# Last expert's rows added by a selection product, the rest gathered in its last group, part of it on GpSimd

### Which function is being tuned?

```python
x = layer_norm(ALPHA * x + g1 * mix, ln_g[i, 0], ln_b[i, 0])
h = x * (1 + sc2) + sh2
logits = h @ w_router
top_logit, top_e = lax.top_k(logits, 2)
gates = softmax(top_logit)
# every expert works on the rows that were routed to it
y_e = (silu(rows @ w1[e]) * (rows @ w3[e])) @ w2[e]
ff = sum over a token's two choices of gate * its row of y_e
x = layer_norm(ALPHA * x + g2 * ff, ln_g[i, 1], ln_b[i, 1])
```

### What was edited?

- The residual rows (the first norm's scale and shift, row by row) are made by GpSimd during experts 0 to 3, from coefficient rows that ScalarE's queue writes to DRAM and a broadcast load brings back. g2 comes as a broadcast row too.
- The gathers are issued in the last expert's last group, as soon as the four weight slots under their targets are free. The rows of the last expert are zeros in what they fetch. The last expert's result is not stored.
- In that group ScalarE multiplies each tile's first choice by its gate. VectorE adds the second choice; for tiles 0 and 2 it also multiplies by g2 and adds the residual rows, for tiles 1 and 3 GpSimd does these two.
- VectorE builds a matrix that has a token's gate in the column of its row in the last expert; TensorE transposes it, and after the last down product it adds, in PSUM, the known part (by the identity) and this matrix times the last expert's result, which VectorE has multiplied by g2 on its way out of PSUM.
- The moments and the first step of the norm read PSUM. The last expert takes two tiles instead of one tile and a piece if it has over 128 rows.

```diff
-        LNR = put("lnr", [P, 2, D], F32, base)
-        G2R = put("g2r", [P, D], F32, base + 8192)
-        DG = put("dg", [P, KD, P], F32, base + 12288)
-        YG = [[put(f"yg{i}{c}", [P, D], F32, base + 16384 + 8192 * i + 4096 * c) for c in range(2)] for i in range(4)]
...
-        DGA = put("dga", [P, 8, P], F32, base + 69632)
...
+        NEWC = put("new_rows_coef", [P, 2, D], F32, r2 + 32768)
+        G2R = put("g2r", [P, D], F32, r2 + 32768)
+        PICK = put("pick", [P, 4, CAP], F32, r2 + 36864)
...
+        YG = [[put(f"yg{i}{c}", [P, D], F32, base + 8192 * i + 4096 * c) for c in range(2)] for i in range(4)]
+        LNR = put("lnr", [P, 2, D], F32, o_hi)
+        M = put("picked", [P, 2, T], F32, o_hi + 8192)
...
-            sp.wait_ge(ys_b, NE + 1)
-            store_pieces(sp, NE - 1, last_pieces)
-            last_used = t.n(("raw", WHERE[5][0]))
-            t.skip(("raw", WHERE[5][0]), -1)
+            for r in range(6):
+                raw_end[r] = t.n(("raw", r))
+                t.skip(("raw", r), -1)
+
+            def last_rows(n):
+                sp.dma_start(G2R[:], row_d[0:1, 2 * D:3 * D].partition_broadcast(P)).then_inc(g2_in, 16)
+                sp.wait_ge(up_done[0], n)
+                sp.dma_start(LNR[:], lnrow.rearrange("p (a n) -> p a n", a=2)).then_inc(lnr_in, 16)
+
+            sp.wait_ge(xt_full, 4 * NE)
+            last_rows(NE * GROUPS)
...
+            def next_rows(e):
                 pool.sem_inc(pool_turn, 1)
                 pool.dma_start(XG[:], rows(xg_d, e + 1)).then_inc(xg_in, 16)
+
+            def residual_rows(i):
+                pool.dma_start(NEWC[:], row_d[0:1, 0:2 * D].partition_broadcast(P).rearrange(
+                    "p o (a n) -> p (o a) n", a=2)).then_inc(coef_in, 16)
+                pool.wait_ge(coef_in, i * 16 + 16)
+                at = XR[:, i:i + 1, :]
+                pool.tensor_tensor(at, at, NEWC[:, 0:1, :], ALU.mult).then_inc(new_rows, 1)
+                pool.wait_ge(new_rows, i * 2 + 1)
+                pool.tensor_tensor(at, at, NEWC[:, 1:2, :], ALU.add).then_inc(new_rows, 1)
+                pool.wait_ge(new_rows, i * 2 + 2)
+
+            pool.wait_ge(rows_out, 32)
+            for e in range(NBLK):
+                pool.wait_ge(xt_full, e * 4 + 4)
+                residual_rows(e)
+                next_rows(e)
+                store(e, e + 1, True)
+            with pool.Fori(NBLK, NE - 1) as e:
+                pool.wait_ge(xt_full, e * 4 + 4)
+                next_rows(e)
                 store(e, e + 1, True)
             n_over = pool.value_load(RI[0:1, 12:13], min_val=0, max_val=MAX_OVER)
-            store(NE - 1, NE, False)
+
+            def gather():
+                for i in range(4):
+                    for c in range(2):
+                        pool.indirect_dma_start(YG[i][c][:, :], None, yg_d[:, :],
+                                                bass.IndirectOffsetOnAxis(ap=BACK[:, c, i:i + 1], axis=0)
+                                                ).then_inc(yg_in[i], 16)
+
+            def odd_rows(over=0):
+                pool.wait_ge(g2_in, 16 * (over + 1))
+                for j, i in enumerate((1, 3)):
+                    n = 2 * over + j + 1
+                    pool.wait_ge(both_ready, n)
+                    pool.tensor_tensor(YG[i][0][:], YG[i][0][:], G2R[:], ALU.mult).then_inc(scaled_rows, 1)
+                    pool.wait_ge(scaled_rows, n)
+                    pool.tensor_tensor(YG[i][0][:], YG[i][0][:], XR[:, i, :], ALU.add).then_inc(wp_ready, 1)
+
+            pool.wait_ge(back_ready, 1)
+            for r in range(4):
+                pool.wait_ge(raw_used[r], raw_end[r])
+            gather()
+            odd_rows()
...
+            def coefficient_rows():
+                to = row_d[0:1, :].rearrange("o (a k p) -> (o p) a k", a=3, p=P)
+                act.dma_start(to[:, 0:2, :], COEF[:, 3, 2:4, :],
+                              allow_slow_non_contiguous=True).then_inc(rows_out, 16)
+                act.dma_start(to[:, 2, :], MOD[:, 0, 88:96], allow_slow_non_contiguous=True).then_inc(rows_out, 16)
...
+            def first_choice(i, over=0):
+                act.wait_ge(yg_in[i], 32 * (over + 1))
+                act.activation(YG[i][0][:], YG[i][0][:], ACT.Copy, scale=GA[:, 0, i:i + 1]).then_inc(part_ready, 1)
+
+            def final_group():
+                silu(0)
+                first_choice(0)
+                hidden(0)
+                high(5)
+                silu(1)
+                first_choice(1)
+                hidden(1)
+                act.wait_ge(m_full, 1)
+                act.activation(M[:, 0, :], PS[:, 1, :], ACT.Copy)
+                act.activation(M[:, 1, :], PS[:, 3, :], ACT.Copy).then_inc(m_ready, 1)
+                first_choice(2)
+                first_choice(3)
...
             act.preload_act_table(ACT.Sqrt)
-            act.wait_ge(dg_ready, 1)
             for i in range(4):
-                for c in range(2):
-                    ins = act.activation(DGA[:, 2 * i + c, :], ident, ACT.Copy, scale=GA[:, c, i:i + 1])
-            ins.then_inc(dga_ready, 1)
-            act.wait_ge(g2_full, 1)
-            act.activation(G2R[:].rearrange("p (b n) -> p b n", b=2), PS[:, 4:6, :], ACT.Copy).then_inc(g2_ready, 1)
-            for i in range(4):
-                act.wait_ge(zf_ready, i + 1)
-                act.activation(JUNK[0][:], ZF[i][:], ACT.Copy, scale=1.0 / D, accum_out=ST[:, 0, i:i + 1]).then_inc(st_ready, 1)
-                act.activation(JUNK[1][:], ZF[i][:], ACT.Square, scale=D ** -0.5, accum_out=ST[:, 1, i:i + 1]).then_inc(st_ready, 1)
+                act.wait_ge(y_mixed, i + 1)
+                act.activation(wide_rows(JUNK[0][:]), mixed_banks(i), ACT.Copy, scale=1.0 / D,
+                               accum_out=ST[:, 0, i:i + 1]).then_inc(st_ready, 1)
+                act.activation(wide_rows(JUNK[1][:]), mixed_banks(i), ACT.Square, scale=D ** -0.5,
+                               accum_out=ST[:, 1, i:i + 1]).then_inc(st_ready, 1)
...
+            step(dve.tensor_scalar(RF[:, 7:8], RF[:, 7:8], float(P), float(T), ALU.is_gt, ALU.mult))
...
+            def pick_last():
+                step(dve.memset(ONE[:], 1.0))
+                step(dve.tensor_tensor_scan(IOTA[:], ONE[:], ONE[:], -1.0, ALU.mult, ALU.add))
+                for i in range(4):
+                    ins = dve.tensor_scalar(PICK[:, i, :], IOTA[:], POS_L[:, i:i + 1], GATE_L[:, i:i + 1],
+                                            ALU.is_equal, ALU.mult)
+                ins.then_inc(pick_ready, 1)
+
+            def known_rows(i, over=0):
+                dve.wait_ge(part_ready, 4 * over + i + 1)
+                step(dve.scalar_tensor_tensor(out=YG[i][0][:], in0=YG[i][1][:], scalar=GA[:, 1, i:i + 1], in1=YG[i][0][:],
+                                              op0=ALU.mult, op1=ALU.add))
+                dve.wait_ge(g2_in, 16 * (over + 1))
+                step(dve.tensor_tensor(YG[i][0][:], YG[i][0][:], G2R[:], ALU.mult))
+                dve.wait_ge(new_rows, 2 * NBLK)
+                dve.tensor_tensor(YG[i][0][:], YG[i][0][:], XR[:, i, :], ALU.add).then_inc(w_ready, 1)
+
+            def both_choices(i, over=0):
+                dve.wait_ge(part_ready, 4 * over + i + 1)
+                dve.scalar_tensor_tensor(out=YG[i][0][:], in0=YG[i][1][:], scalar=GA[:, 1, i:i + 1], in1=YG[i][0][:],
+                                         op0=ALU.mult, op1=ALU.add).then_inc(both_ready, 1)
+
+            def final_group():
+                pick_last()
+                low_part(4)
+                gated(0)
+                known_rows(0)
+                hidden(0)
+                gated(1)
+                low_part(5)
+                hidden(1)
+                both_choices(1)
+                dve.wait_ge(y_full, NE)
+                dve.wait_ge(ys_free, NE)
+                dve.tensor_tensor(wide_rows(YS[:, 0, :]), PS[:, 4:6, :], wide_rows(G2R[:]), ALU.mult).then_inc(ys_a, 1)
+                dve.tensor_tensor(wide_rows(YS[:, 1, :]), PS[:, 6:8, :], wide_rows(G2R[:]), ALU.mult).then_inc(ys_b, 1)
...
-            last_group(NE)
+            final_group()
+            both_choices(3)
+            known_rows(2)
...
-            for k in range(KD):
-
-                ins = dve.tensor_scalar(DG[:, k, :], ident, MOD[:, 0, 88 + k:89 + k], float(D), ALU.mult, ALU.mult)
-            ins.then_inc(dg_ready, 1)
-            dve.wait_ge(spread_full, 4)
-            for i in range(4):
-                ins = affine_tile(XR, i, 0, 2)
-            ins.then_inc(xr_ready, 1)
...
-            def mixed(i):
-                dve.wait_ge(y_mixed, i + 1)
-                b = (2 * i + 6) % 8
-                z = ZF[i][:].rearrange("p (b n) -> p b n", b=2)
-                fstep(dve.tensor_tensor(z, PS[:, b:b + 2, :], G2R[:].rearrange("p (b n) -> p b n", b=2), ALU.mult))
-                dve.tensor_tensor(ZF[i][:], ZF[i][:], XR[:, i, :], ALU.add).then_inc(zf_ready, 1)
...
```

(201 more changed lines are left out.)

14 lines of the change are left out of this document (7 added, 7 removed).

### Where does the old version spend its time?

How to read it: one execution, slowest core, us unless ns; L and a number is a source line. 1 busy time by engine, 2 the same in 40 slices (tenths; PEclk the granted TensorE clock), 3 DMA queues, 4 the chain that set the end, 5 groups by cost and what they waited for, 6 DMA issues and landing times.

```text
span 2228.5 us, 33544 instructions
## 1 busy us (share of the span) xinstructions
PE 2130.0 (96%) x12096; PEld 1699.8 (76%) x12097; DVE 1522.0 (68%) x1408; ACT 1137.2 (51%) x1293; POOL 368.4 (17%) x247
## 2 busy tenths in 40 slices
PE   6999999999999999699999999999999999999995
PEld 4866688888888888578777788888888887666883
DVE  3467766666677534589766544569999996555986
ACT  4146635222223522377655533457888875445772
POOL 0030005999990000100000000000000000000001
PEclk8999999999999999799999999999999999999998
DMA  8582023545442222499666854569999996557974
GB/s 324 203 300 79 2 97 132 188 171 207 170 189 95 76 94 114 155 373 374 270 250 241 319 200 177 184 232 402 350 409 375 385 366 251 210 210 274 374 279 159
DMA packets 78097, 515.86 MB, mean 231 GB/s; under 512 B 9008, under 2 KB 9264, under 8 KB 20944
## 3 DMA queue, kind: packets, MB, share of 16 engines
q1 hardware_dynamic: 61696, 442.85, 51.7%
q0 software_dynamic: 16336, 72.11, 8.6%
HBM read 482.41 MB, written 32.51 MB: 231 GB/s over the span
## 4 chain that ended last, share of the span: by engine, by line
PE 89%; DVE 5%; ACT 2%; DMA 2%; issue 2%; SPq 0%; POOL 0%; DVEq 0%; ACTq 0%; POOLq 0%
PE ps L1876 25%; PE ps L1878 25%; PE ps L1877 24%; PE ps L2252 3%; PE ps L2328 2%; PE ps L593 1%; PE ps L2318 1%; PE ps L626 1%; PE ps L637 1%; DVE lo L1212 1%; DMA raw_pair<-w_mod 1%; PE ps L1935 1%; DVE fl L1516 1%; PE ps L2054 1%; DVE nrm L557 0%
## 5 line engine op out<-in xcount | busy, mean ns | idle before, releaser
L1876 PE MATMUL ps<-ah,hi 128*128 128x512 f32 (+1 forms) x768 | 284.9, 371 | 5.8 <-DVE al L1377 2.4
L1877 PE MATMUL ps<-al,hi 128*128 128x512 f32 (+1 forms) x768 | 283.1, 369 | 0.0
L1878 PE MATMUL ps<-ah,lo 128*128 128x512 f32 (+1 forms) x768 | 283.0, 368 | 0.0
L1460 DVE TENSOR_TENSOR lo<-raw,hi 128x2048 fp32r<-128x2048 f32 x112 | 255.8, 2284 | 0.0
L1460 DVE TENSOR_TENSOR lob<-raw_pair,hib 128x2048 fp32r<-128x2048 f32 x112 | 251.8, 2283 | 3.4 <-DMA dispatched_x<-ht,di 3.0
L1460 DVE TENSOR_TENSOR loa<-raw_pair,hia 128x2048 fp32r<-128x2048 f32 x112 | 251.1, 2284 | 1.1 <-ACT hia L982 1.1
L1212 DVE TENSOR_TENSOR lo<-raw_pair,hi 128x2048 fp32r<-128x2048 f32 x59 | 193.2, 3278 | 76.7 <-ACT hi L871 74.4
L982 ACT ACTIVATE hia<-raw_pair 128x2048 fp32r<-128x2048 f32 x112 | 214.3, 1915 | 51.6 <-DMA raw_pair<-w_moe 51.6
L982 ACT ACTIVATE hi<-raw 128x2048 fp32r<-128x2048 f32 x112 | 214.8, 1918 | 10.7 <-DMA raw<-w_moe 10.7
L982 ACT ACTIVATE hib<-raw_pair 128x2048 fp32r<-128x2048 f32 x112 | 214.9, 1920 | 3.0 <-DMA raw_pair<-w_moe 3.0
L1876 PE MATMUL ps<-hib,xth 128*128 128x512 f32 x504 | 203.0, 403 | 5.2 <-issue 5.2
(11 more groups left out here) (315 smaller groups left out, 4040.9 us busy)
## 6 DMA issues: line engine op xcount, KB each, us to landing
raw_pair<-w_moe SPq DMA_DIRECT2D x224, 1024.0 KB, 6.0
raw<-w_moe SPq DMA_DIRECT2D x112, 1024.0 KB, 5.8
raw_pair<-w_pre SPq DMA_DIRECT2D x59, 1024.0 KB, 4.9
raw_pair<-w_mod SPq DMA_DIRECT2D x20, 1024.0 KB, 7.4
raw_pair<-w_mod POOLq DMA_DIRECT2D x14, 1024.0 KB, 5.1
rawm<-w_mod POOLq DMA_DIRECT2D x14, 1024.0 KB, 5.3
dispatched_x<-zt POOLq DMA_DIRECT2D x22, 512.0 KB, 10.8
xg<-dispatched_x POOLq DMA_DIRECT2D x8, 1024.0 KB, 11.6
```

Of the source, the lines that this page charges most:

```text
L1460: dve.tensor_tensor(LO_OF[j], raw8(r), HI_OF[j].bitcast(F32), ALU.subtract).then_inc(raw_used[r], 1)
L1876: pe.matmul(outp, wh, ah, start=first, stop=False, skip_group_check=True)
L1877: pe.matmul(outp, wh, al, start=False, stop=False, skip_group_check=True)
L1878: return pe.matmul(outp, wl, ah, start=False, stop=last, skip_group_check=True)
```

### How long did it take before?

| | |
|---|---|
| median time, three runs | 2230.75 us (2230.55 to 2233.11) |
| profiled execution, span | 2228.5 us |
| TensorE busy | 2130.0 us (96%) |
| VectorE busy | 1522.0 us (68%) |
| ScalarE busy | 1137.2 us (51%) |
| GpSimd busy | 368.4 us (17%) |
| DMA moved | 515.86 MB, mean 231 GB/s |

### Did it help?

The edit hardly moved the run time (+0.26%).

The changed kernel takes 2238.1 us, the median of eight runs (2233.74 to 2241.4), against 2230.65 us before (2228.98 to 2233.67). The ratio to before is 1.0026, with an interval of 1.0018 to 1.0035: slower, by a little over a quarter per cent.

The account below looks back on a forecast made before the run. The prediction took a serial tail of 47 us after the last expert's product as the bound. The new tail ends at 2209, 19 us less; 4 us of expert costs leave about 15 us gain: 2216 us, 8 in 10 between 2208 and 2223.

Parts of the forecast that it names:

- the small coefficient transfers and the added branches: In the experts: small coefficient transfers and added branches on TensorE, together with VectorE slowed by GpSimd's work, cost 4 us.
- GpSimd's residual rows: In experts 0 and 3: while GpSimd works, VectorE's 128x2048 pass takes 3.28 us instead of 2.28; counted within the 4 us.
- The last product 4.5 us later: Last group: gather's tile 0 handled before the hidden tile, with three 1.25 us VectorE passes; last product ends at about 2186.
- VectorE at its first norm step 29.8 us after the last group's first silu: Tail: after the last product VectorE has two PSUM passes, one for tile 3, three for tile 2, about 7.5 us, reaching 2193.5.
- A tile's period of 3.3 us: Tail: period falls from 5.3 us to about 3.3, set by ScalarE's moments and VectorE; four tiles bring VectorE to about 2206.
- 3 us for the last store: End of the tail: the last output transfer adds 3 us after VectorE's end at about 2206, giving 2209.
- The other side: Experts 0 to 3: GpSimd's passes and tiny transfers stall each by 5 us, last group waits longer: 2235 us; slower 0.02.

### Why was the prediction wrong?

The forecast was 2216 us, faster; measured were 2238.1 us, slower. Of the miss some 16.6 us lie in the experts and 5.7 in the tail. The main cause of the slowdown is the pair of transfers that write the coefficient rows to DRAM as 3072 single floats at the start of expert 0, together with GpSimd's residual rows in experts 0 to 3. Put alone into the old kernel, the transfers cost 10.9 us (2240.8 against 2229.9). Replaced by transfers of whole rows (with other numbers in them) in the changed kernel, they gave back 10.4 us; the residual rows left out gave back 11.7 us. With both out, and the gated hidden tile made first in the last group, the kernel took 2216.1 us. It leaves out the scale and shift of the residual rows, so it is no kernel to use. But its last group started 0.9 us earlier than in the old kernel, counted from expert 0, where the changed kernel's starts 20.6 us later.

- **The step that failed: "the small coefficient transfers and the added branches" with GpSimd's passes at 4 us in all.** It measured 20.6 us. The forecast called the transfers small and had no row for them. Their price is in pieces: they held ScalarE's queue 11 us, so that expert 0's first silu came 6.3 us late; they took 22.7 and 28.4 us to land; and for 11 us the DMA engines, 91% busy, moved 88 GB/s instead of 356, while a 1 MB weight load took 16.4 us. The old kernel keeps those engines 90% busy and TensorE 100% busy there, and nothing was caught up later: with the transfers alone the old kernel was 9.0 us late at the third group and 9.2 at the last one.
- **GpSimd's residual rows: mechanism right, size too small.** The forecast took VectorE's 128x2048 pass as slowed from 2.28 to 3.28 us, the mean of 59 passes of an earlier stage. That mean mixes passes that met GpSimd with passes that did not (the row below this list has the shortest, median and longest). On the timeline 33 passes took 2.29 us and 26, all while GpSimd worked, 3.1 to 5.8, so a slowed pass costs 2.2 us more on the average and not 1.0. In experts 0 and 3 a pair of passes took 7.7 and 8.0 us instead of 4.5, with VectorE 95% busy otherwise, and expert 3 lost 3.0 us there; expert 1 lost 4.3 behind a weight load that took 12.4 us, in a stretch that also carries the result's store and the new 1 MB broadcast. What the 4.3 us are due to stays open: without the residual rows expert 1 lost 0.4 us, but 3.5 when the float transfers were out too, behind a load of 13.2 us. Alone (whole rows for floats) the residual rows delay the last group by 8.5 us, the transfers alone by 9.2; together 20.6, 16.9 and 20.3 in three profiles.
- **The last product 4.5 us later: the number right (4.4), the reason wrong.** The forecast blamed the wait for the gather in front of the hidden tile. With that work moved behind the hidden tile the product started only 0.4 us sooner, the tail grew to 55.2 us and the kernel took 2240.1 us. What held it was the gated hidden tile behind the selection matrix and a remainder pass: TensorE idled 3.46 us, and its next 24 products ran at a mean granted clock of 0.78, 2.0 us more than at 1.00. With the gated tile made first (and both costs in the experts out), the product started as early as in the old kernel. That the number came out is luck: the product started 6.0 us later, and took 3.0 us at a granted clock of 1.00 where the old kernel's, behind 1.83 us of idle TensorE, took 4.6 us at 0.63.
- **VectorE at its first norm step 29.8 us after the last group's first silu: it was 33.8.** The forecast had VectorE's passes at full speed beside GpSimd's. Two of its passes over tile 2 took 3.25 us each instead of 1.23 beside GpSimd's, 4 us. With GpSimd's tail passes given to VectorE, the kernel took 2234.2 us, 3.9 us less, and its tail 47.2 us. The help costs more than it takes over.
- **A tile's period of 3.3 us, and 3 us for the last store: nearly.** From VectorE's first norm step to its last the four tiles took 14.1 us where 12.5 were forecast, as TensorE's sums for tile 2 came late and VectorE waited 2.0 us for that tile's moments: TensorE had stood idle 4.98 us for VectorE's slowed pass, and its first four products then took 3.62 us at a granted clock of 0.51, where the same four for tile 3 took 1.88 at 1.00. With all passes on VectorE the four tiles took 11.5 us. In all the tail took 51.0 us from the silu, 5.7 more than forecast, and 13.8 less than before.
- **The other side was named too cheaply.** Stalls by the tiny transfers and GpSimd's passes were written down as the way to 2235 us, and "slower" was given a chance of 2 in 100, although the sum held no row for a transfer in single floats at all. A term without a row deserved a wider range.

The row of the old kernel from which the mean of 3.28 us comes; shortest, median and longest in ns:

```profile
L1212 DVE TENSOR_TENSOR lo<-raw_pair,hi x59: 2283/2293/5834, 29.8 to 879.2; 128x2048 fp32r<-128x2048 f32 x59
```

On the shared access of VectorE and GpSimd, the Trainium skill's SBUF — State Buffer, SBUF: two separate sides, states an exclusive lock on the shared port pair, for a VectorE operation with two SBUF inputs against a GpSimd operation that reads SBUF. The trace agrees: beside GpSimd such passes took 3.25 us for 1.23, and a pass with one input in PSUM took 1.22.

### What carries over to other kernels?

Price a transfer by its pieces, not by its bytes: 3072 floats cost this kernel more than 10 us, by way of the queue that issues them and of the loads behind them, at a place where the old kernel had its DMA engines 90% busy. Before using the mean of a row as a price, look at its shortest and longest: a mean of 3.28 us stood for passes of 2.3 and of 3.1 to 5.8. Before moving an elementwise pass from VectorE to GpSimd, look whether VectorE has two-input passes over SBUF at that time; if it has and is the engine that ends last, the move can lengthen the chain, as here by 3.8 us. In a last group that is to take on extra work, what TensorE waits for comes first in each queue, and the new work goes where the queue was idle.

### What did the runs show of the hardware?

- Two transfers of 2048 and 1024 single floats from SBUF to DRAM occupied the issuing queue for 11.0 us and, in the old kernel, 13.6 us, though the first was issued in 0.4. It is the second that held the queue. Both landed only after 22.7 to 30.3 us, and beside them the DMA engines moved 88 to 95 GB/s in all, where they moved 356 in the old kernel, at a busy share of 0.91 to 0.94 against 0.90.
- GpSimd's pass over 128x1024 floats took 2.35 us, and 3.1 to 4.3 beside VectorE's passes over two SBUF tiles, of which one over 128x1024 took 3.25 us instead of 1.23: both engines lose when they meet.
- After 3.46 us of idle TensorE the granted clock was 0.78 over the next 7.9 us, that is, part of them at the lower of its two levels, 1.2 GHz: the first products came 0.43 us apart and the later ones 0.23, and an idle stretch cost 2.0 us again after its end.
